# Gates stage: later roots for the key norms, earlier raw keys, last quarter stored group by group

## The edit

The positions of raw, roots, sums and unit within the items are moved; `sums` uses the table of `roots`, `out_free` is also asked by VectorE at a quarter's first item, and the last quarter's groups are stored singly, as the first quarter's are. The work of each engine stays the same.

```diff
--- before.py
+++ after.py
@@ -762,10 +762,9 @@
     CN = NT // L
     TT = NT // P
     ITEMS = 2 * RU
-    RAW_AT = {0: 1, ITEMS + 3: 2, 2 * ITEMS + 3: 3}
-    ROOTS_AT = {4: 0, ITEMS + 2: 1, 2 * ITEMS - 1: 2, 3 * ITEMS - 1: 3}
-    SUMS_AT = {5: 0, ITEMS + 2: 1, 2 * ITEMS - 1: 2, 3 * ITEMS - 1: 3}
-    UNIT_AT = {6: 0, ITEMS + 2: 1, 2 * ITEMS - 1: 2, 3 * ITEMS - 1: 3}
+    RAW_AT = {0: 1, ITEMS: 2, 2 * ITEMS: 3}
+    ROOTS_AT = {ITEMS - 1: 0, ITEMS + 4: 1, 2 * ITEMS + 3: 2, 3 * ITEMS + 3: 3}
+    UNIT_AT = {ITEMS: 0, ITEMS + 5: 1, 2 * ITEMS + 4: 2, 3 * ITEMS + 4: 3}
     IRING = 9
     with ExitStack() as ctx:
         sb = lambda n, s: ctx.enter_context(nc.sbuf_tensor("gates_" + n, s, F32))
@@ -818,22 +817,27 @@
                         sp.dma_start(dst[:, n * CN:(n + 1) * CN, at],
                                      out[:, n % 2, :, group(first):group(last) + RU].rearrange(
                                          "p c m t -> p c (m t)")).then_inc(S[f"saved{n % 2}"], 16)
-                    if n == 0:
-                        done(sp, "csum_out", RU)
+                    if n in (0, TN - 1):
+                        ends = n * ITEMS + RU, (n + 1) * ITEMS
+                        done(sp, "csum_out", ends[0])
                         save("csum0", "csum0")
-                        done(sp, "kd", RU)
+                        done(sp, "kd", ends[0])
                         save("kd_0", "kd_0")
-                        done(sp, "kn", 1)
+                        done(sp, "kn", n + 1)
                         save("kk", "kk")
-                        done(sp, "csum_out", ITEMS)
+                        if n == TN - 1:
+                            done(sp, "b1", ends[0])
+                            save("b1_0", "b1_0")
+                        done(sp, "csum_out", ends[1])
                         save("csum1", "csum1")
-                        done(sp, "kd", ITEMS)
+                        done(sp, "kd", ends[1])
                         save("kd_1", "kd_1")
-                        done(sp, "kk", 1)
-                        load(2)
-                        done(sp, "b1", RU)
-                        save("b1_0", "b1_0")
-                        done(sp, "b1", ITEMS)
+                        if n == 0:
+                            done(sp, "kk", 1)
+                            load(2)
+                            done(sp, "b1", ends[0])
+                            save("b1_0", "b1_0")
+                        done(sp, "b1", ends[1])
                         save("b1_1", "b1_1")
                         continue
                     done(sp, "csum_out", n * ITEMS + RU)
@@ -849,7 +853,7 @@
                         load(n + 2)
                     save("csum1", "kd_1")
                 sp.wait_ge(S["saved0"], 16 * (len(GATES) + 2))
-                sp.wait_ge(S["saved1"], 64)
+                sp.wait_ge(S["saved1"], 16 * (len(GATES) + 2))
 
             @block.tensor
             def _(pe):
@@ -882,8 +886,8 @@
                         pe.wait_ge(S["w_in"], 16)
                     if g >= 1:
                         running(g - 1, *items[g - 1])
-                    if g in SUMS_AT:
-                        sums(SUMS_AT[g])
+                    if g in ROOTS_AT:
+                        sums(ROOTS_AT[g])
                 running(len(items) - 1, *items[-1])
 
             @block.scalar
@@ -978,6 +982,7 @@
                         for m in range(1, TN):
                             copy_row(m)
                     if i == 0:
+                        out_free(dve, n)
                         dve.wait_ge(S[f"k_in{n % 2}"], 16 * (n // 2 + 1))
                     done(dve, "iclr", g + 1)
                     done(dve, "kd", g - 1)
```

## What the kernel has to compute

```python
w_raw = w0 + einsum('btr,drc->dbtc', tanh(xw), w2)
decay = exp(-exp(-softplus(-w_raw) - 0.5))
iclr = sigmoid(a0 + einsum('btr,drc->dbtc', xa, a2))   # one for each direction
kk = heads(k * k_k)
kk = kk * rsqrt(sum(kk * kk, axis=-1, keepdims=True) + 1e-12)
kd = k[None] * (1.0 + (iclr - 1.0) * k_a)
b = heads(iclr) * kk[None]
```

## Where the time went without the edit

| what | value |
|---|---|
| median of 3 runs | 3335.56 us (3333.07 to 3337.65) |
| the profiled execution's own time, its span | 3333.1 us, 3331.3 us |
| first and last instruction of the gates phase, first load of the recurrence | 804.66, 946.41 to 947.09, 958.17 us |
| products b1 on GpSimd (L939) | 32, mean 1455 ns, the first at 853.9 us |
| kd (L962), keep (L984), csum copy (L969) on VectorE | 32 each, mean 1204, 925 and 682 ns |
| unit keys on VectorE (L956) | 16, mean 685 ns |
| stores of the gates: 3 of 4096 KB, 3 of 3072 KB, 7 of 1024 KB | 11.7, 11.0 and 5.0 us from issue to landing (median) |

### Profiler output for the unedited kernel

The page is one execution under the profiler, slowest core; times in us unless marked ns, Lnnn a source line. Parts: engine busy times, 40 slices in busy tenths (PEclk is TensorE's granted clock), DMA queues, the critical chain, the costliest instruction groups (busy, mean ns, idle before and its releaser), DMA issues. The chain is left out here.

```text
span 3331.3 us, 63159 instructions
## 1 busy us (share of the span) xinstructions
PE 3048.5 (92%) x26252; PEld 2443.2 (73%) x26252; DVE 1575.8 (47%) x2033; ACT 1053.2 (32%) x2012; POOL 774.0 (23%) x875
## 2 busy tenths in 40 slices
PE   7878989998756999998899899999999999899999
PEld 4554548886436998997566688888888887688887
DVE  4565542334657555543645744444444444343343
ACT  4435541112433444433344311211111211222222
POOL 4434540000734767761223400000000000000000
PEclk9999999999877999998999999999999999899999
DMA  3322122332585333323455311111111111621221
GB/s 114 133 83 40 38 54 64 76 71 70 190 294 177 118 117 111 116 88 101 161 172 166 113 52 50 50 44 50 50 50 44 38 50 38 253 98 49 99 98 35
DMA packets 235249, 317.56 MB, mean 95 GB/s; under 512 B 80569, under 2 KB 163001, under 8 KB 232210
## 3 DMA queue, kind: packets, MB, share of 16 engines
q1 hardware_dynamic: 230130, 308.99, 29.0%
q10 hardware_dynamic: 4896, 5.38, 0.5%
HBM read 211.17 MB, written 103.14 MB: 94 GB/s over the span
## 5 line engine op out<-in xcount | busy, mean ns | idle before, releaser
L91 PE MATMUL up_p<-h_hi,up_w_hi 128*128 128x512 f32 x1408 | 549.9, 391 | 11.1 <-DVE h_lo L2158 4.2
L92 PE MATMUL up_p<-h_lo,up_w_hi 128*128 128x512 f32 x1408 | 549.0, 390 | 0.0
L93 PE MATMUL up_p<-h_hi,up_w_lo 128*128 128x512 f32 x1408 | 549.0, 390 | 0.0
L2108 ACT COPY up_raw<-up_p 128x512 f32<-128x512 f32 x176 | 103.5, 589 | 754.5 <-PE up_p L93 748.0
L91 PEld LDWEIGHTS up_p<-h_hi,up_w_hi 128*128 128x128 f32 x1408 | 265.0, 188 | 67.7 <-issue 8.6
L93 PEld LDWEIGHTS up_p<-h_hi,up_w_lo 128*128 128x128 f32 x1408 | 265.1, 188 | 55.3
L92 PEld LDWEIGHTS up_p<-h_lo,up_w_hi 128*128 128x128 f32 x1408 | 265.2, 188 | 55.2 <-issue 0.2
L2170 DVE TENSOR_SCALAR up_con<-up_raw,vecs_sb 128x2048 f32<-128x2048 f32 (+2 forms) x45 | 59.5, 1323 | 497.9 <-ACT up_raw L2108 497.8
L91 PE MATMUL down_p<-down_act_hi,down_w_hi 128*128 128x512 f32 x704 | 274.8, 390 | 18.9 <-DVE down_act_lo L2324 18.9
L92 PE MATMUL down_p<-down_act_lo,down_w_hi 128*128 128x512 f32 x704 | 274.6, 390 | 0.0
L93 PE MATMUL down_p<-down_act_hi,down_w_lo 128*128 128x512 f32 x704 | 274.6, 390 | 0.0
(11 more groups left out here) (246 smaller groups left out, 6332.2 us busy)
## 6 DMA issues: line engine op xcount, KB each, us to landing
rec_inp<-gate_chunks SPq DMA_DIRECT2D x64, 512.0 KB, 3.6
down_act<-act_out SPq DMA_DIRECT2D x88, 256.0 KB, 2.8
up_w<-in_w_up SPq DMA_DIRECT2D x42, 512.0 KB, 3.9
act_out<-up_con SPq DMA_DIRECT2D x21, 1024.0 KB, 4.3
first_w<-in_w_attn SPq DMA_DIRECT2D x24, 512.0 KB, 4.0
rkv_chunks<-rwkv_project_mix SPq DMA_DIRECT2D x12, 1024.0 KB, 6.5
gate_chunks<-gates_out SPq DMA_DIRECT2D x3, 4096.0 KB, 11.7
down_w<-in_w_down SPq DMA_DIRECT2D x22, 512.0 KB, 13.5
```

What stands on the lines that cost most here:

```text
L91: pe.matmul(out, w_hi, x_hi, start=start, stop=False)
L92: pe.matmul(out, w_hi, x_lo, start=False, stop=False)
L93: return pe.matmul(out, w_lo, x_hi, start=False, stop=stop)
L2108: nc.scalar.copy(raw[:, half, 1 + n * NT:1 + (n + 1) * NT], p_u[:, half, n]).then_inc(S["copied_" + c], 1)
```

## Expected

The prediction took ScalarE's stalls to set the gates stage, with no engine full. Its terms, 17 us taken away, 16 given back and 1 saved at the end, sum to about -2 us: 3333 us, range 3324 to 3342.

## Timing with the edit

Change in run time: +0.32%.

The changed kernel takes 3343.36 us (median of 12 runs, 3339.91 to 3349.20); the kernel before, on the same chip, 3335.28 us (12 runs). The ratio is 1.0032, 95% interval 1.0022 to 1.0042. The medians lie 8.1 us apart, which is a quotient of 1.0024; the recorded ratio is not that quotient, and 0.32% would be 10.7 us. So the change costs 8 to 11 us.

The account below looks back on a forecast made before the run.

Parts of the forecast that it names:

- Taking away ScalarE's waits for the sums: Gates stage, before the roots: later sums and roots remove the 9.35 and 4.68 us waits and part of 7.78, about 17 us.
- Giving it back through the ring of nine: Gates stage, quarters three and four: later unit keys run the ring dry, 7 and 6 us, first wait 3 longer; together 16 us.
- the sum: Whole gates stage: 17 us taken away, 16 given back, 1 saved at the end; 17 - 16 + 1, about -2 us.
- Last products some 3 us behind VectorE: End of the gates stage: the last quarter's eight products start behind item 28, end some 3 us behind VectorE, giving 1 us back.
- Earlier group stores clear the queue and may save 2 us: End of the gates stage: last stores still wait for the last item, but earlier group stores clear the queue, perhaps saving 2 us.
- The way to the other side: Gates stage: both new ring stalls as long as 9.44 us, last products 5 us later still, 3344 us; slower by over 0.2%: 0.15.

## Afterwards

### Why the prediction was wrong

I predicted 3333 us (range 3324 to 3342), no change being likeliest; the median is 3343.36 us, slower by 0.32%, outside the range. The gates phase works through four quarters of the tokens, and SyncE stores each quarter's outputs, 7 MB. Times "into the phase" count from the first load of keys; the phase ends with the recurrence's first load.

**The main cause.** The phase ends when its last stores have landed, and the new tables make stores late. The deeper roots and unit keys hold back GpSimd's products: 4 MB of quarter three were issued 117.8 us into the phase where it was 108.0. The DMA engines moved nothing from 917 to 924 us (56 GB/s from 915 to 925 us, 359 before), and then had 14 MB of stores (14.7 million bytes) to write, 40 us at the 400 and then 340 GB/s that they reached. The last engine ended 1.2 us later than before; from there to the recurrence it was 16.4 us, 11.1 before. With the changed kernel's order of work kept and quarter three's outputs stored singly, so that three of them could leave into that gap, the phase fell from 160.0 to 153.6 us (153.5 before the change) and the kernel to 1.0012 of the kernel before (1.0002 to 1.0022), though the engines ended where they did.

The tables do it, and not the single stores. With the old stores of the last quarter put back and the new tables kept, the kernel was still at 1.0029 (1.0017 to 1.0042), there by another store: the last quarter's 4 MB waited for products behind the late unit keys and left 138.2 us into the phase and not 132.9, and the phase grew by the same 5.3 us. With only the raw keys made early, and roots and unit keys at their old places, that store left at 130.2 us, the phase was 150.9 us and the kernel at 0.9994 (0.9980 to 1.0008).

The phase accounts for 6.5 us of the 8 to 11 us lost. The rest is open: each phase is read from one execution, and the kernel with quarter three stored singly had the old phase and was still slower by 1.3 us in the medians and 0.12% by the ratio.

**Taking away ScalarE's waits for the sums, 17 us.** Right: the waits of 7.78, 9.35 and 4.68 us ahead of the roots became 0.62, 1.55 and 1.23 us, so 18.4 us went, and 20.4 us over all waits for the sums (28.4 to 8.0 us).

**Giving it back through the ring of nine (the nine places for sigmoids, which come free when GpSimd's products are made), 16 us.** Right: 18.3 us. The two new waits were forecast at 7 and 6 us and measured 7.88 and 6.83 us; the first was forecast at some 12 us and measured 13.04 us. The net gain of VectorE, 1.8 us, was near the 1 us of the sum.

**Last products some 3 us behind VectorE.** Right: 3.0 us (949.24 and 946.28 us).

**"Earlier group stores clear the queue and may save 2 us".** This is the step that failed, in sign and size. I looked at the last quarter's 3 MB only and took for granted that the queue is clear ahead of them. What was not asked is when quarter three's 4 MB leave, if products of quarter three come later. The sum had the time behind VectorE's last instruction 1 us shorter, products included; it went from 11.1 to 19.4 us. The single stores cleared nothing: 7 MB of quarter three were ahead of them, an issue took up to 7.8 us, and in 1 KB pieces they went at 340 GB/s and not 400. Put alone into the kernel before, they left no earlier than the 4 MB store had (132.9 us into the phase) and made the phase 3.3 us longer, without a difference in the kernel's time that can be told (1.0008, 0.9996 to 1.0019).

**The way to the other side** that the prediction named (ring stalls as long as 9.44 us, last products 5 us later, 3344 us) has nearly the time and not the reason: the stalls were shorter than that, and the last engine ended 1.2 us later than before.

What makes quarter three's store late, link by link: unit keys of quarter two end at 877.1 us (869.1 before); the raw keys of quarter three wait for them and stand ahead of all eight products of quarter two; the next load of keys waits for these and is issued at 898.52 us (894.88 before), among 7 MB of stores; GpSimd waits for it 10.65 us, and the raw keys (8.4 us) stand ahead of the four products the store needs. Moving only the last raw keys behind these four products issued the store at 109.4 us, so that link is shown; moving only quarter three's roots and unit keys back changed it by 0.5 us, so depth in quarter three itself is not what makes it late. Beside the kernel in which only the raw keys are early, one shift runs through the whole chain: the raw keys of quarter three begin 71.7 us into the phase and not 64.7, the load of keys is issued at 92.9 and not 86.2, and the store at 117.8 and not 110.9 us. GpSimd waited as long for the keys there (10.48 us). So of the 9.8 us by which the store is late, 2.9 come with the early raw keys and 6.9 with quarter two's late unit keys, as far as the traces show; quarter two's depth was not run by itself.

### What to carry to other kernels

When work is moved later inside a phase that ends in a barrier, ask for each store what it waits for, and sum the bytes that are left from that time on at the rate the DMA engines reach: if that sum ends behind the last engine, the stores set the end, however well the engines run. Ask it again for each way of cutting the stores, as another one of them may then be the last to wait. Look for the stretch in which the DMA engines idle ahead of a full one, and send what is ready into it; splitting stores where the queue is already full only makes the pieces smaller. When two waits exchange places, as roots and ring here, count what hangs on the moved piece downstream: loads, buffers and stores too.

### What the runs showed of the hardware

- Writing the gates to memory went at 399 to 405 GB/s in pieces of 3 and 4 KB and at 340 to 343 GB/s in pieces of 1 KB in the stretches shown, with all 16 DMA engines busy in both cases (a share of 1.02 to 1.04 by the profile).
- With several stores outstanding, SyncE's issue of a 1 MB store took 3.0 us each at the end, which is the time 1 MB needs at 343 GB/s (3.06 us), and once 7.8 us; the data's readiness no longer decides when a store leaves.
- TensorE's granted clock differs little between the two kernels: it was 1.00 (2.4 GHz) in both from 925 to 935 us, and 0.50 (1.2 GHz) once TensorE had no more work, in the tail. In both it was also 0.50 in a stretch with work (915 to 918 us before, 920 to 923 us now), behind 2.2 and 3.0 us in which TensorE had nothing to do.
